# Modulation weights loaded by GpSimd's queue, an earlier first expert list, and modulation rows spread by TensorE

**Profile.** The page is one execution under the profiler, slowest core; times in us unless marked ns, Lnnn a source line. Parts: engine busy times, 40 slices in busy tenths (PEclk is TensorE's granted clock), DMA queues, the critical chain, the costliest instruction groups (busy, mean ns, idle before and its releaser), DMA issues.

```text
span 4065.1 us, 52121 instructions
## 1 busy us (share of the span) xinstructions
PE 2912.0 (72%) x18500; PEld 1618.1 (40%) x18500; DVE 2661.8 (65%) x6276; ACT 1043.0 (26%) x2490; POOL 2344.1 (58%) x2218
## 2 busy tenths in 40 slices
PE   4577678678766778586687768766876687675756
PEld 3346236335423544262355335422542355242402
DVE  0338766865876686467757665876587658764764
ACT  0112322412332141223222222332233222312121
POOL 0003774675576467446754775577657764774565
PEclk7788789788877888787888879868887888787858
DMA  7767999999999999999998999999999999999998
GB/s 269 281 245 291 410 396 416 384 407 397 401 374 384 386 395 372 328 378 372 399 405 328 395 383 415 395 401 390 413 398 395 389 406 393 391 363 359 348 343 324
DMA packets 362538, 1515.85 MB, mean 373 GB/s; under 512 B 44168, under 2 KB 46472, under 8 KB 341768
## 3 DMA queue, kind: packets, MB, share of 16 engines
q0 software_dynamic: 316480, 1151.48, 73.1%
q1 hardware_dynamic: 39056, 301.81, 18.7%
q10 hardware_dynamic: 6744, 59.25, 3.9%
HBM read 1492.05 MB, written 22.35 MB: 373 GB/s over the span
## 4 chain that ended last, share of the span: by engine, by line
DVE 27%; PE 24%; DMA 23%; issue 12%; POOL 9%; ACT 3%; ACTq 1%; SPq 0%; DVEq 0%; POOLq 0%
DMA vbuf<-in_peer_v,idxs 10%; DVE ubuf L1236 9%; DMA ubuf<-in_peer_u,idxs 8%; PE ACC L1525 6%; POOL ubuf L562 5%; PE B L1503 5%; POOL vbuf L571 4%; PE B L1490 2%; PE ACC L1531 1%; DMA W<-in_w_big 1%; PE B L1306 1%; PE B L1281 1%; DVE J L1092 1%; DVE J L1125 1%; DVE J L1129 1%
## 5 line engine op out<-in xcount | busy, mean ns | idle before, releaser
L562 POOL DMA_INDIRECT ubuf<-in_peer_u,idxs x1088 | 1180.6, 1085 | 1186.3 <-issue 626.9
L1525 PE MATMUL ACC<-vbuf,diag 64*64 64x512 f32 x4096 | 1256.4, 727 | 632.4 <-DMA vbuf<-in_peer_v,idxs 492.4
L571 POOL DMA_INDIRECT vbuf<-in_peer_v,idxs x1088 | 1145.6, 1053 | 505.8 <-issue 314.6
L1236 DVE CUSTOM_DVE_ANT_0 ubuf<-ubuf,h2p 128x1024 f32<-128x1024 f32 x960 | 1144.9, 1222 | 260.4 <-DMA ubuf<-in_peer_u,idxs 259.6
L1527 PE MATMUL ACC<-vbuf,diag 64*64 64x512 f32 x4096 | 1256.3, 728 | 0.0
L1525 PEld LDWEIGHTS ACC<-vbuf,diag 64*64 64x64 f32 x4096 | 281.6, 154 | 1349.8 <-issue 598.7
L770 ACT ACTIVATE diag<-ident,a 128x128 f32<-128x128 f32 x1024 | 355.2, 394 | 1090.6 <-DVE a L1191 1057.6
L778 ACT ACTIVATE a<-a 128x2 f32<-128x2 f32 x544 | 110.4, 203 | 923.9 <-DVE a L1236 913.7
L1306 PE MATMUL B<-hT,W 128*128 128x128 f32 x2560 | 310.9, 285 | 19.0 <-DMA W<-in_w_big 14.8
L1306 PEld LDWEIGHTS B<-hT,W 128*128 128x128 f32 x2560 | 303.9, 200 | 51.4 <-issue 25.7
L1503 PEld LDWEIGHTS B<-hT,W 128*128 128x128 f32 x2560 | 291.3, 193 | 35.6 <-issue 31.5
(11 more groups left out here) (268 smaller groups left out, 3520.0 us busy)
## 6 DMA issues: line engine op xcount, KB each, us to landing
W<-in_w_big SPq DMA_DIRECT2D x110, 2048.0 KB, 10.9
ubuf<-in_w_ada ACTq DMA_DIRECT2D x16, 2048.0 KB, 11.9
ubuf<-in_peer_u,idxs POOLq DMA_INDIRECT x1088
vbuf<-in_peer_v,idxs POOLq DMA_INDIRECT x1088
vbuf<-in_w_ada ACTq DMA_DIRECT2D x8, 2048.0 KB, 13.5
W<-in_w_misc SPq DMA_DIRECT2D x10, 1056.0 KB, 8.5
J<-dram_mod SPq DMA_DIRECT2D x10, 1024.0 KB
J<-dram_mod SPq DMA_DIRECT2D x10, 512.0 KB
```

The source lines that it names most:

```text
L562: g.indirect_dma_start(out=ubuf[:, i % R, e % G, :], out_offset=None, in_=ins["peer_u"], in_offset=off).then_inc(u_in[e % SLOTS_UV], 16)
L571: g.indirect_dma_start(out=vbuf[:, v // G % R, v % G, :], out_offset=None, in_=ins["peer_v"], in_offset=off).then_inc(v_in[v % SLOTS_UV], 16)
L1236: last = V.tensor_tensor_reduce(row, row, h2s[u], 1.0, 0.0, ALU.mult, ALU.add, a4[:, i % R, 0, j:j + 1])
L1525: T.matmul(ACC[0][rows, :], diag[rows, i % R, j, rows], vbuf[rows, i % R, j, 0:512], start=first, stop=done, skip_group_check=True)
```

**Timings so far.**

- median of 3 runs: 4059.61 us (4055.25 to 4066.64)
- profiled execution: 4067.0 us, its span 4065.1 us
- busy share of the span: TensorE 72%, VectorE 65%, GpSimd 58%, ScalarE 26%
- DMA, share of 16 engines' span: gathers 73.1%, sync queue's kind 18.7%, ScalarE's 3.9%
- HBM read: 1492.05 MB
- chain that ended last: VectorE 27%, TensorE 24%, DMA 23%, issue 12%, GpSimd 9%

**Reference program.**

```python
mod = silu(c) @ w_ada + b_ada                  # 1 + 8 conditions, 6 x 1024 columns a layer
sh1, sc1, g1, sh2, sc2, g2 = split(mod, 6)
h = rmsnorm(x, norm1_g) * (1 + sc1) + sh1
mix = concat(deltanet(h @ w_in), window_attention(h @ w_in)) @ w_out
x = x + g1 * mix
h2 = rmsnorm(x, norm2_g) * (1 + sc2) + sh2
# peer: 8 heads, the best 16 pairs of sub-keys of each: 128 experts a token
eidx, gate = product_key_topk(h2 @ wq, sub_keys)
a = gelu(einsum('td,tkd->tk', h2, u_tab[eidx])) * gate
x = x + g2 * einsum('tk,tkd->td', a, v_tab[eidx])
```

**Modification.** The 2 MB loads of w_ada and the stores of `mod` are issued by GpSimd instead of ScalarE, the bias and gain rows by the sync queue. Weights of the first tile wait for two modulation pieces instead of one. Modulation pieces lie at other seams, and none is left in the query projection. In unit 0 the first quarter of the expert list is computed after the first of four key sorts and released without its softmax. The rows g1, sh2 and 1+sc2 are loaded as nine rows each, into the tile `h`; TensorE spreads them over the 128 partitions into PSUM by a product with a 0/1 matrix `pick`, ScalarE copies g1 to SBUF, and VectorE reads the others from PSUM.

```diff
+            for n in range(3):
+                load(n)
...
+            for n in range(L * MB):
+                if n + 3 < L * MB:
+                    pool.wait_ge(mod_ps, n + 1)
+                    load(n + 3)
+                if n % 4 == 1 and n > 4:
+                    store(n // 4 - 1)
+            store(L * MODS - 1)
...
-                    sp.wait_ge(mod_ps, 1)
+                    edges(0)
+                    sp.wait_ge(mod_ps, 2)
...
+                        wait("hT_ps", 2)
+                        settle()
+                        for v in (G1, SH2, A2):
+                            sp.dma_start(h[32 * v:32 * v + 9, :],
+                                         outs["mod"][layer, 0:9, D * (2 + v):D * (3 + v)]).then_inc(w_in["rows"], 16)
...
-                        wait("mix_sb", 1)
-                        settle()
-                        sp.dma_start(g1, mod_rows(layer, batch, 2 * D, D)).then_inc(w_in["gate1"], 16)
-                        sp.dma_start(J[:, 0, 0:2 * D], mod_rows(layer, batch, 3 * D, 2 * D)).then_inc(w_in["norm2"], 16)
...
                 wait("wo_ps", 2)
-                dve.wait_ge(w_in["gate1"], 16 * (u + 1))
-                for i in range(2):
-                    last = V.tensor_tensor(h[:, 512 * i:512 * i + 512], B[i][:], g1[:, 512 * i:512 * i + 512], ALU.mult)
-                link(last)
-                link(V.tensor_tensor(x[:], x[:], h[:], ALU.add))
-                dve.wait_ge(w_in["norm2"], 16 * (u + 1))
-                norm(wait, 4, x[:], h2, A2, sh2).then_inc(s["h2_sb"], 1)
+                wait("gate_sb", 1)
+                for half, bank in zip(HALVES, B[0:2]):
+                    last = V.tensor_tensor(gated_mix[:, half], bank[:], gated_mix[:, half], ALU.mult)
+                last.then_inc(s["wo_used"], 1)
+                wait("wo_used", 1)
+                link(V.tensor_tensor(x[:], x[:], gated_mix, ALU.add))
+                norm(wait, 4, x[:], h2, B[3:5], B[0:2]).then_inc(s["h2_sb"], 1)
...
                     halves(u, i)
+                    if u == 0 and i == 0:
+                        pairs(0)
+                        weigh(u, 0, 2)
...
+                def spread_row(v, banks):
+
+                    for half, bank in zip(HALVES, banks):
+                        last = T.matmul(bank[:], pick[32 * v:32 * v + 9, int(batch), :], h[32 * v:32 * v + 9, half],
+                                        start=True, stop=True)
+                    last.then_inc(s["row_ps"], 1)
...
+                spread_row(G1, (B[2], B[5]))
                 wait("mixT_sb", 2)
...
+                spread_row(A2, B[3:5])
+                wait("wo_used", 1)
+                spread_row(SH2, B[0:2])
```

More of the change, by code:

```diff
@@ L65 @@
     sc_ps=1, sc_max=1, sc_exp=1, pT_ps=4, pT_sb=4, pv_ps=1, mix_sb=1, kv_kept=1,
-    mixT_ps=2, mixT_sb=2, wo_ps=2, h2_sb=1, h2T_ps=2, h2T_sb=2, wq_ps=4, wq_sb=4, keys_ps=4,
+    mixT_ps=2, mixT_sb=2, wo_ps=2, wo_used=1, row_ps=3, gate_sb=1, h2_sb=1, h2T_ps=2, h2T_sb=2, wq_ps=4, wq_sb=4, keys_ps=4,
     keys_sb=4, square_sb=4, root_sb=4, acc_ps=1, x_out=1)
@@ L91 @@
 LOWER, UPPER = slice(0, P // 2), slice(P // 2, P)
+HALVES = (slice(0, D // 2), slice(D // 2, D))
 FIRST = 4
-MOD_SEAMS = dict(swq=1, z=1, misc=1, qkv=1, decay=1, kk=1, **{f"half{i}": 1 for i in range(LEVELS)},
-                 state=1, scores=1, softmax=1, pv=1, norm2=1, wq0=1, wq1=1, wq2=1)
+MOD_SEAMS = dict(swq=1, z=2, misc=1, qkv=2, decay=1, kk=2, **{f"level{i}": 1 for i in range(LEVELS)},
+                 state=1, scores=1, softmax=1, pv=1, norm2=1)
 assert sum(MOD_SEAMS.values()) == L * MB - FIRST + 1
@@ L103 @@
 SIDE = [sum(len(chunks(v)) for v in range(u)) % 2 for u in range(L * UNITS)]
-FIRST_DUE = dict(conv1=1, conv2=2, hswq=2, hz=2, hmisc=1)
+FIRST_DUE = dict(conv0=1, conv1=1, conv2=2, hswq=2, hz=1, hmisc=1)
 assert sum(FIRST_DUE.values()) == DUE[0]
@@ L187, in trunk @@
         lcons = sb("lcons", [P, L, 4 + 4 + 8 + P + 1])
+        pick = sb("pick", [P, 2, P])
         causal = masks[:, 0:P]
@@ L215, in trunk @@
         s = {n: sem(n) for n in PER_UNIT}
-        w_in = {c: sem("in_" + c) for c in CHUNKS + ["keys", "norm2", "gate1"]}
+        w_in = {c: sem("in_" + c) for c in CHUNKS + ["keys", "rows"]}
         const_in, cst, sel_in = sem("const_in"), sem("cst"), sem("sel_in")
@@ L265, in old_cache @@
             return (wslot(u, "cache")[:, n * 1024:n * 1024 + 1024].rearrange("p (b n) -> p b n", b=NB) for n in range(2))
-        A2, sh2, g1 = J[:, 0, D:2 * D], J[:, 0, 0:D], J[:, 1, 0:D]
+        gated_mix = J[:, 0, 0:D]
+        G1, SH2, A2 = range(3)
         keys_w = [U1, BT, QK, decay]
@@ L295, in program @@
             for _ in range(FIRST):
-                next(spare)
+                next(spare, None)
             for seam in head(0):
@@ L349, in _ @@
             sp.dma_start(sel[:], ins["sel"]).then_inc(sel_in, 16)
+            sp.dma_start(pick[:, :, :], ins["pick"]).then_inc(sel_in, 16)
             for l in range(L):
@@ L352, in _, with edges @@
                 sp.dma_start(cws[:, l, :, :], ins["cw"][l]).then_inc(layer_in, 16)
[L354 to L358, removed]
+            def edges(l):
+                for j in range(MODS):
+                    src = ins["b_ada"][l, 2048 * j:2048 * j + 2048].rearrange("(q n) -> q n", q=4)
+                    sp.dma_start(modrow[MODS * l + j], src.unsqueeze(1).to_broadcast([4, 32, 512])).then_inc(ba_in[l], 16)
+                for name, rows in GAINS.values():
+                    src = ins[name][l].rearrange("(q n) -> q n", q=2)
+                    sp.dma_start(modgain[l][rows], src.unsqueeze(1).to_broadcast([2, 32, 512])).then_inc(ba_in[l], 16)
             def prompt_end(layer):
@@ L422, in _ @@
                 sp.dma_start(x[:], outs["xbuf"][layer, tile] if layer else ins["xs"][tile]).then_inc(s["x_in"], 16)
-                if tile == 0 or batch:
+                if u == 0:
+                    edges(0)
+                    sp.wait_ge(mod_ps, 2)
+                    settle()
+                elif tile == 0 or batch:
                     sp.dma_start(masks[:], ins["masks"][tile]).then_inc(masks_in, 16)
@@ L426, in _ @@
                     sp.dma_start(masks[:, 2 * P:3 * P], ins["masks"][tile, :, 2 * P:3 * P]).then_inc(masks_in, 16)
-                if u == 0:
-                    sp.wait_ge(mod_ps, 1)
-                    settle()
                 for n, c in enumerate(chunks(u)):
                     at = (SIDE[u] + n) % 2
+                    if u == 0 and c == "conv2":
+                        sp.dma_start(masks[:], ins["masks"][tile]).then_inc(masks_in, 16)
+                        edges(1)
                     if c == "conv1" and batch:
@@ L503, in _ @@
             g = nc.gpsimd
-            g.memset(zeros[:], 0.0)
-            g.memset(ones[:], 1.0).then_inc(cst, 1)
-            pool.wait_ge(cst, 1)
             def settle():
@@ L530, in mod_rows, with load, store @@
                 return m[0].partition_broadcast(P)
-            clear(0)
+            def load(n):
+                l, j = divmod(n, MB)
+                g.dma_start(ada[n % 3], ins["w_ada"][l, j]).then_inc(wa_in[n % 3], 16)
+            def store(b):
+                l, j = divmod(b, MODS)
+                pool.wait_ge(mod_sb, b + 1)
+                dst = outs["mod"][l, :, 2048 * j:2048 * j + 2048].rearrange("c (q n) -> q c n", q=4)
+                g.dma_start(dst, modrow[b]).then_inc(mod_out[l], 16)
+            for n in range(3):
+                load(n)
+            g.memset(zeros[:], 0.0)
+            g.memset(ones[:], 1.0).then_inc(cst, 1)
+            pool.wait_ge(cst, 1)
+            clear(0)
+            for n in range(L * MB):
[5 more added lines that the diff above has]
+            store(L * MODS - 1)
             for stored in mod_out:
@@ L639, in head, with exp @@
                 yield "hmisc"
+            def exp(u, part, n):
+                gate = gates[:, u % 2, part]
+                act.wait_ge(top_sub, n)
+                A.activation(gate, gate, ACT.Exp).then_inc(top_exp, 1)
             def tail(u):
[L642 to L647, removed]
                 if u == 0:
                     for n, seam in enumerate(HEAD):
-                        if n in (0, 1, 2, 4):
+                        if n in (1, 2, 4):
                             q = min(n, 3)
-                            exp(slice(32 * q, 32 * q + 32), q + 1)
+                            exp(u, slice(32 * q, 32 * q + 32), q + 1)
                         yield seam
@@ L656, in tail @@
                     yield from HEAD[:-1]
-                    exp(slice(0, EXPERTS), u + 4)
+                    exp(u, slice(0, EXPERTS), u + 4)
                     yield HEAD[-1]
@@ L737, in body @@
                     A.copy(hT[:, 4 * i:4 * i + 4, :], four(B[3 + i])).then_inc(s["mixT_sb"], 1)
+                wait("row_ps", 1)
+                for half, bank in zip(HALVES, (B[2], B[5])):
+                    last = A.copy(gated_mix[:, half], bank[:])
+                last.then_inc(s["gate_sb"], 1)
```

(70 more changed lines are left out.)

**After the run.** Faster: a run takes 1.4% less time than it did.

The changed kernel took 4005.72 us (median of 4 runs, 3996.28 to 4009.77) beside 4063.12 us before: ratio 0.9858, 95% interval 0.9834 to 0.9882, 57 us less. The profiled execution took 3996.28 us, its span 3994.4 us.

A forecast was written before the change was run, and what follows sets the result against it. The prediction took the main part as limited by bytes and the start by a chain of waits. 20 + 25 + 25 = 70 us off 4059.6 gave 3990 us, range 3940 to 4035.

The forecast's parts named there:

- 25 us net: Main part: nine rows replace 15.7 MB of repeated rows, 39 us, against perhaps 3 us per tile of added work; 25 us net.
- Its reading that the DMA engines are nine tenths busy: After the first 400 us: DMA engines nine tenths busy or more in every slice, about 390 GB/s, so limited by bytes.
- The early release: Start, first expert list: releasing after the first pair stage saves about half of 51 us before the first expert product, 25 us.
- The loads' new queue: Start: modulation loads issued by GpSimd instead of ScalarE win back about half of two waits, 20 us.
- The late refill: Start: ScalarE issues loads in program order, so a free buffer can stay empty; GpSimd can refill once TensorE has read it.
- The other wait: Start, at 130 us: second wait for modulation weights, 19.84 us; about half of it and the first wait expected back.
- The other side: Norm handovers stall every tile's expert products 8 us and bandwidth eats the start's gain: about 4080 us; slower 0.04.
- The other half of that fear: Start: its gain is eaten by bandwidth, the second condition for about 4080 us.

**Why the prediction was right, and where its terms were wrong.**

The forecast was 3990 us in a range of 3940 to 4035, from three gains: 20 us from modulation loads that no longer wait in ScalarE's program order, 25 us from releasing the first expert list early, and 25 us net from 15.7 MB of repeated rows that are no longer loaded. The kernel took 4005.72 us, 57 us less than before. Direction and size were right, the size in part by luck: two of the three terms were far too large, the third was met for another reason than the one given, and a gain of some 18 us was not in the sum. (Its reading that the DMA engines are nine tenths busy in every slice after the start is near, not exact: two slices stand at eight.)

**Main cause: the repeated rows, and of these the two batch tiles.** With the rows loaded repeated again and all else changed, the kernel took 4034.78 us: 29.1 us of the 57. The forecast of 25 us net was close by luck. It rested on bytes, spread evenly over ten tiles, and it did not follow from its own terms: 39 us of bytes less 3 us for each of ten tiles is 9 us, not 25. The form of two loads was the cost. In the kernel before, with the batch tiles' rows taken from one source row in place of eight, the bytes the same, the time fell from 4062.26 to 4035.83 us, 26.4 us. The load from eight rows held the whole DMA at 216 GB/s for 22 us, where the stretch ahead of it ran at 414 GB/s, and VectorE stood still 17.3 and 13.4 us for its two parts. At the second batch tile the rate was 228 GB/s for 23 us. The eight ordinary tiles lost four fifths of the bytes that the forecast counted, 31 us at its 400 GB/s, and what is left for them is about 3 us, within the noise. That is net of the products, copies and handovers that replaced the loads, and no run separates the two.

**The early release was over-sized: 25 us forecast, 8.5 us measured** (4014.23 us with the list released late; the intervals overlap). The first gather did come 28 us earlier by it, but the first expert product only 14.8 us. GpSimd filled the buffers with four rounds and then stood still 15 us, and VectorE, which runs in order, went on sorting until 333.7 us before it took the first product. The forecast took the time between the sort and the first product, in which three pair stages lay and not two, as if half of it could be cut out; it is VectorE's own work, and only its order changed.

**The loads' new queue gave nothing: 20 us forecast, none measured.** With these loads issued by ScalarE again, at the changed kernel's seams, the kernel took 4007.71 us, 2.0 us more than the changed kernel; by their ratios to the kernel before, 0.9856 and 0.9858, there is no difference. The late refill that the forecast saw was there: before, the first buffer had been read by 17 us and its next load was issued at 36.38 us, after at 14.06 us, and TensorE used it at 25.33 us in place of 57.67 us. But VectorE's first modulation sum needs bias and gain rows as well, and it waited for these until 58.8 us, beside 61.5 us for the weights before. Issuing these rows had held ScalarE before and now held the sync queue. The other wait, at 130 us, measured 19.84 us before and 21.78 us after. With the rows near the head of the sync queue, that queue moved 0.36 MB from 10 to 40 us, while GpSimd's moved 11.44 MB of weights. Put ahead of the weights in GpSimd's own queue, the rows let the first sum run at 40.98 us, and the first gather came 10.1 us earlier; the kernel took 3992.31 us. So the wait could have been shortened, but not by giving the weights a queue of their own. What that is worth in time is open: with the rows near the head of the sync queue, where the first gather came no earlier, the kernel took 3991.35 us.

**What the sum left out.** 57.4 - 29.1 - 8.5 - 2.0 leaves some 18 us, if the runs add up. The likely place is the modulation pieces' new seams. On the chain of work up to the first key sort, TensorE's modulation products took 33.7 us before and 19.2 us after, and the sort began 17.6 us earlier, at 291.98 in place of 309.61 us. Of this lead 12.9 us were won by the end of norm 2, and 4.7 us behind it, up to the sort, where three pieces lay before and none is left. With the loads by ScalarE but the new seams the sort began at 297.50 us. Neither the seams nor the holding back of the first tile's weights was undone alone, so this is argued from the traces, not shown by a run. The forecast read the move as a change of place and gave it no time.

**The other side did not come.** The forecast feared handovers between TensorE and VectorE in the norm. After the change VectorE's gate waits only for the output projection (82.2 us in ten tiles; before, 54.8 us in five tiles and 17.3 us for the repeated row in one), and it stood idle in no tile ahead of the two steps of the norm that read the spread rows. TensorE waited for the nine-row loads 18.4 us in all, in the two batch tiles. The other half of that fear, a start whose gain is eaten by bandwidth, did not come either: with the rows loaded repeated again, the lead was 31.2 us in the first unit and 30.7 us in the ninth.

**What to carry to other kernels.**

Before counting bytes, look in the trace for stretches where the rate falls at a full DMA share, and ask which transfer's form is the cause: here the form of two tiles' loads, 1.5 MB each, cost 26.4 us, and taking away those of eight other tiles, of the same size, gave about 3 us net. An early release is worth only what the in-order engine that consumes it can take at once. When a load moves to another queue, ask which small transfers on the remaining queues now share the engines with it, and what waits behind them in the stream that issues them.

**What the runs showed of the hardware.**

The rate of a repeated load followed the outer dimension of its source. Eight rows repeated 16 times: 216 GB/s for the whole core, with gathers and weights in flight beside it, and 405 GB/s with one row repeated 128 times in its place. Four bias rows repeated 32 times, and two gain rows repeated 32 times, almost alone in the changed kernel (start and end, us, busy us (count) of PE, PEld, DVE, ACT, POOL; clock; DMA share; GB/s):

```profile
62.00:71.00 9.00, 3.06 (x13) 2.66 (x14) 2.04 (x5) 4.39 (x10) 0.00 (x0) 0.50 0.26 106
72.00:75.00 3.00, 3.00 (x25) 3.00 (x25) 0.00 (x0) 0.00 (x0) 0.00 (x0) 0.87 0.13 51
```

Issuing such a load can hold the engine that issues it: with the bias and gain rows first on the sync queue beside 2 MB loads, two loads of 128 KB took 20.08 and 17.21 us to issue. Whether the loads in flight or the rows ahead of them cause this is not shown.
